# A Trainium2 transformer block: its first modulation formed in two column halves, with the first projection chunk started on eight of its sixteen input blocks

**Profiler page.** The page is one execution under the profiler, slowest core; times in us unless marked ns, Lnnn a source line. Parts: engine busy times, 40 slices in busy tenths (PEclk is TensorE's granted clock), DMA queues, the critical chain, the costliest instruction groups (busy, mean ns, idle before and its releaser), DMA issues.

```text
span 2253.8 us, 27464 instructions
## 1 busy us (share of the span) xinstructions
PE 1985.2 (88%) x9063; PEld 1184.8 (53%) x9063; DVE 1221.9 (54%) x1331; ACT 457.4 (20%) x685; POOL 115.8 (5%) x169
## 2 busy tenths in 40 slices
PE   2279989999998999799967999999999999989997
PEld 1248768767776877688853333333333333333332
DVE  6975646645545555533282555554555455544555
ACT  2132332232223222522120111111111111111111
POOL 2000000000001000020010000000000000000000
PEclk8589999999998999899977999999999999999998
DMA  8935435626453644472265999999999999999995
GB/s 333 393 134 179 168 110 196 209 70 215 168 178 107 212 160 173 153 243 96 108 238 236 411 412 409 406 408 400 402 406 411 403 406 401 406 400 402 401 414 238
DMA packets 134026, 631.96 MB, mean 280 GB/s; under 512 B 14128, under 2 KB 14232, under 8 KB 80336
## 3 DMA queue, kind: packets, MB, share of 16 engines
q1 hardware_dynamic: 126064, 598.78, 68.8%
q0 software_dynamic: 7904, 32.42, 4.3%
HBM read 628.49 MB, written 12.62 MB: 284 GB/s over the span
## 4 chain that ended last, share of the span: by engine, by line
PE 52%; DMA 33%; DVE 8%; issue 3%; ACT 2%; POOL 1%; SPq 1%; DVEq 0%; ACTq 0%; POOLq 0%
DMA m_raw<-in_w 31%; PE psum L1377 11%; PE psum L1379 11%; PE psum L1378 11%; PE psum L1632 8%; PE psum L1621 3%; DVE ada_acc L962 2%; PE psum L1660 2%; DMA ada_raw<-in_w_ada 2%; PE psum L1468 1%; PE psum L1408 1%; PE psum L1517 1%; PE psum L1505 1%; DVE h L1206 1%; PE psum L1389 1%
## 5 line engine op out<-in xcount | busy, mean ns | idle before, releaser
L1632 PE MATMUL psum<-m_raw,xT 128*64 128x512 f32 x1056 | 514.0, 606 | 69.6 <-DMA m_raw<-in_w 59.4
L1633 PE MATMUL psum<-m_raw,xT 128*64 128x512 f32 x1056 | 516.4, 608 | 0.0
L1377 PE MATMUL psum<-w_hi,act_hi 128*128 128x512 f32 x1152 | 462.5, 401 | 35.2 <-DVE w_lo L1008 25.8
L1379 PE MATMUL psum<-w_hi,act_lo 128*128 128x512 f32 x1152 | 452.4, 393 | 0.0
L1378 PE MATMUL psum<-w_lo,act_hi 128*128 128x512 f32 x1152 | 451.6, 392 | 0.0
L1307 DVE TENSOR_TENSOR x<-x,psum 128x1024 f32<-128x1024 f32 x264 | 322.0, 1221 | 204.0 <-PE psum L1621 203.9
L1008 DVE TENSOR_TENSOR w_lo<-w_raw,w_hi 128x1024 fp32r<-128x1024 f32 x144 | 176.2, 1224 | 270.4 <-ACT w_hi L756 267.5
L1632 PEld LDWEIGHTS psum<-m_raw,xT 128*64 128x64 f32 x1056 | 122.3, 136 | 323.4 <-issue 321.2
L1377 PEld LDWEIGHTS psum<-w_hi,act_hi 128*128 128x128 f32 x1152 | 218.5, 190 | 85.7 <-issue 31.8
L1379 PEld LDWEIGHTS psum<-w_hi,act_lo 128*128 128x128 f32 x1152 | 218.0, 189 | 47.0
L1378 PEld LDWEIGHTS psum<-w_lo,act_hi 128*128 128x128 f32 x1152 | 218.7, 190 | 44.4
(11 more groups left out here) (268 smaller groups left out, 1498.8 us busy)
## 6 DMA issues: line engine op xcount, KB each, us to landing
m_raw<-in_w SPq DMA_DIRECT2D x396, 1024.0 KB, 23.5
ada_raw<-in_w_ada SPq DMA_DIRECT2D x128, 512.0 KB, 3.5
w_raw<-in_w_in SPq DMA_DIRECT2D x112, 512.0 KB, 4.8
ada_raw<-in_w_ada SPq DMA_DIRECT2D x32, 1024.0 KB, 7.7
w_raw<-in_w_out SPq DMA_DIRECT2D x32, 512.0 KB, 4.1
x_st<-in_x POOLq DMA_DIRECT2D x4, 1024.0 KB, 8.7
x<-in_x POOLq DMA_DIRECT2D x4, 1024.0 KB, 9.7
h_dram<-h POOLq DMA_DIRECT2D x4, 1024.0 KB, 7.5
```

Source lines behind the costliest of these rows:

```text
L1377: mm(psum[:, t, :], act_hi[:, k, tok], wh, start=k == 0, stop=False)
L1379: m = mm(psum[:, t, :], act_lo[:, k, tok], wh, start=False, stop=k == KT - 1)
L1632: mu = mm(psum[0:SLOTS, 4, :], xT[:, k, :], m_raw[c][:, cols], start=k == 0, stop=k == KT - 1)
L1633: mv = mm(psum[SLOTS:P, 4, :], xT[:, k, :], m_raw[c + 1][:, cols], start=k == 0, stop=k == KT - 1)
```

**Starting point.**

- median of 3 runs: 2254.88 us (2254.75 to 2262.49)
- the profiled execution: 2255.42 us, span 2253.8 us
- PE busy: 1985.2 us (88%)
- DVE busy: 1221.9 us (54%)
- ACT busy: 457.4 us (20%)
- DMA: mean 280 GB/s; share of 16 engines 68.8% on the hardware queue

**Reference program.**

```python
mod = silu(c) @ w_ada + b_ada                       # c: (1, 2048), w_ada: (2048, 12288)
sh1, sc1, g1, sh2, sc2, g2 = split(mod, 6)
h = rms_norm(x, norm1_w) * (1 + sc1) + sh1          # x: (512, 2048)
z = h @ w_in                                        # (2048, 7176)
qa, ka, va, fa, qb, kb, vb, gb = split(z)           # fa: 8 columns, the forget gate
log_f = log_sigmoid(fa + forget_bias)               # its running sum is a bias of the attention scores
o_a = forgetting_attention(rms_norm(qa), rms_norm(ka), va, log_f)    # 8 heads of 128
o_b = rms_norm(retention(rotate(qb), rotate(kb), vb)) * silu(gb)     # 8 heads of 128
x = x + g1 * (concat(o_a, o_b) @ w_out)
h2 = rms_norm(x, norm2_w) * (1 + sc2) + sh2
out = x + g2 * hierarchical_moe(h2)                 # 32 experts, top 1 group, top 2 of its 8
```

**Modification.**

- The four groups of w_ada columns come in another order: shift and scale of columns 0 to 1023 (input blocks 0 to 7), then shift and scale of columns 1024 to 2047 (blocks 8 to 15). The first eight weight pieces of the first projection chunk are loaded between them, and rounded and split in between.
- x is normalized by ScalarE (`norm_x`), no longer by VectorE; the blocks are scaled by ScalarE too (`modulate`), in place of `scale_h`.
- TensorE runs each of the 16 blocks of the first projection chunk together with that block of the forget gate, and sums the last two groups of w_ada after block 7. The chain of the forget gate moves into the attention group's loop (weight pieces 9 to 14), ahead of the first scores.
- The remaining loads of w_ada in the first attention group are spread over 16 weight pieces, two by two, in place of 24. The loops over the column groups and over the two attention groups are written out.

```diff
-        def extra_pieces(c):
-
-            return 2 if c % 3 == 2 else 1
+        def first_chunk(g):
+
+            return WC if g == 0 else 0
+
+        def extra_pieces(g, c):
+
+            return 2 if g == 0 or c % 3 == 2 else 1
...
-            with sp.Fori(0, ADA0_GROUPS) as g:
-                for n in range(KT // 2):
-
-                    hold(sp, ada0_used, KT * g + 2 * n + 2)
-                    sp.dma_start(ada0_raw[:, n % ADA0_RING, :].rearrange("p (k n) -> p k n", k=2),
-                                 w_ada[:, 2 * n:2 * n + 2, bass.ds(ADA * g, ADA)]).then_inc(ada0_in[n % ADA0_RING], 16)
...
-            with sp.Fori(0, GROUPS) as g:
+            for g in range(ADA0_GROUPS):
+                m, a = g // 2, g % 2
+                for n in range(KT // 2):
+
+                    hold(sp, ada0_used, KT * g + 2 * n + 2)
+                    sp.dma_start(ada0_raw[:, n % ADA0_RING, :].rearrange("p (k n) -> p k n", k=2),
+                                 w_ada[:, 2 * n:2 * n + 2, D * a + ADA * m:D * a + ADA * (m + 1)]).then_inc(ada0_in[n % ADA0_RING], 16)
+                    if 8 * a + n in (5, 7, 9, 11):
+                        load_w(w_in, FOX_COL[0], 4 * m + (8 * a + n - 5) // 2, 0)
+
+            for g in range(GROUPS):
                 j = 0
-                for c in range(FOX_W):
+                for c in range(first_chunk(g), FOX_W):
                     load_w(w_in, FOX_COL[c // WC] + COLS * g, c, FOX_W * g)
-                    for _ in range(extra_pieces(c)):
+                    for _ in range(extra_pieces(g, c)):
...
+            pool.dma_start(ident[:, :], A["ident"]).then_inc(consts_in, 16)
             for t in range(2):
                 pool.dma_start(x_st[:, t, :], x_rows[t]).then_inc(x_in[t], 16)
-            pool.dma_start(ident[:, :], A["ident"]).then_inc(consts_in, 16)
...
+            def square_x(t):
+
                 act.wait_ge(x_in[t % 2], 16 * (t // 2 + 1))
                 if t > 0:
 
                     act.wait_ge(x_square, t)
                 act.activation(square_out[:, :], x_st[:, t % 2, :], ACT.Square, accum_out=ssq[:, t:t + 1]).then_inc(x_square, 1)
...
+            def norm_x(t):
+
+                act.wait_ge(x_rstd, t + 1)
+                act.activation(x_st[:, t % 2, :], x_st[:, t % 2, :], ACT.Copy, scale=rstd[:, t:t + 1]).then_inc(x_normed, 1)
+
+            def take_xt(t):
+
+                for q in range(4):
+                    act.wait_ge(xt_done, 4 * t + q + 1)
+                    act.activation(act32[:, 4 * q:4 * q + 4, P * t:P * (t + 1)],
+                                   psum[:, q, :].rearrange("p (k s) -> p k s", k=4), ACT.Copy).then_inc(xt_out, 1)
+
+            def modulate(m):
+
+                act.wait_ge(mod0_ready, m + 1)
+                act.wait_ge(xt_out, 4 + 4 * TT)
+                for k in range(8 * m, 8 * m + 8):
+                    act.activation(act32[:, k, :], act32[:, k, :], ACT.Identity, scale=mod_cols[:, 16 + k:17 + k],
+                                   bias=mod_cols[:, k:k + 1]).then_inc(h_scaled, 1)
+                    act.wait_ge(h_scaled, k + 1)
+                    act.activation(act_hi[:, k, :], act32[:, k, :], ACT.Copy).then_inc(act_rounded, 1)
...
+            square_x(0)
+            square_x(1)
+            norm_x(0)
+            norm_x(1)
+            take_xt(0)
+            square_x(2)
+            take_xt(1)
+            square_x(3)
+            norm_x(2)
+            norm_x(3)
+            take_xt(2)
+            take_xt(3)
+            act.wait_ge(f_in, 16)
+            act.activation(f_hi[:, :, :], f_raw[:, :, :], ACT.Copy).then_inc(f_rounded, 1)
+            for m in range(2):
+                for c in range(4 * m, 4 * m + 4):
+                    round_w(c, 0, 0)
+                modulate(m)
...
+                for c in range(first_chunk(g), FOX_W):
                     round_w(c, FOX_W * g, FOX_W // WRING * g)
+                    if g == 0 and c == 11:
+                        forget_log()
+                    if g == 0 and c == 13:
+                        forget_round()
...
-            with dve.Fori(0, ADA0_GROUPS // 2) as m:
-                for a in range(2):
-                    for k in range(KT):
-                        n = k // 2
-                        src = ada0_raw[:, n % ADA0_RING, ADA * (k % 2):ADA * (k % 2 + 1)]
-                        if k % 2 == 0:
-                            dve.wait_ge(ada0_in[n % ADA0_RING], 64 * m + 32 * a + 16 * (n // ADA0_RING + 1))
-                        if k == 0:
-
-                            dve.wait_ge(ada0_sum, 2 * m + a + 1)
-                            dve.tensor_scalar(ada0_acc[:, a, :], src, c_cols[:, 0:1], None, ALU.mult).then_inc(ada0_used, 1)
-                        else:
-
-                            dve.wait_ge(ada0_used, 2 * ADA0_RING + 2 * KT * m + KT * a + k)
-                            dve.scalar_tensor_tensor(ada0_acc[:, a, :], src, c_cols[:, k:k + 1], ada0_acc[:, a, :],
-                                                     ALU.mult, ALU.add).then_inc(ada0_used, 1)
-                        if k == 3:
-                            dve.wait_ge(x_rstd, 2 * m + a + 1)
-                            dve.tensor_scalar(x_st[:, a, :], x_st[:, a, :], rstd[:, bass.ds(2 * m + a, 1)], None, ALU.mult).then_inc(x_normed, 1)
...
-            for k in range(KT // 2):
-                scale_h(k)
-            dve.wait_ge(ada0_sum, 2 + 4)
-            chain(dve.tensor_tensor(mod_cols[:, 24:32], psum[:, 7, 0:8], vec_cols[:, 24:32], ALU.add))
-            chain(dve.scalar_tensor_tensor(mod_cols[:, 24:32], mod_cols[:, 24:32], 1.0, vec_cols[:, 104:112], ALU.add, ALU.mult))
-            for k in range(KT):
-                if k < KT // 2:
-                    scale_h(KT // 2 + k)
...
+            def mod0(m):
+
+                dve.wait_ge(ada0_sum, 2 + 2 * m + 2)
+                sh, sc = slice(8 * m, 8 * m + 8), slice(16 + 8 * m, 24 + 8 * m)
+                dve.tensor_tensor(mod_cols[:, sh], psum[:, 5 + m, 0:8], vec_cols[:, sh], ALU.add)
+                chain(dve.tensor_tensor(mod_cols[:, sc], psum[:, 5 + m, 8:16], vec_cols[:, sc], ALU.add))
+                dve.scalar_tensor_tensor(mod_cols[:, sc], mod_cols[:, sc], 1.0, vec_cols[:, 96 + 8 * m:104 + 8 * m],
+                                         ALU.add, ALU.mult).then_inc(mod0_ready, 1)
+
+            def split_h(k):
+
                 dve.wait_ge(act_rounded, k + 1)
                 dve.tensor_tensor(act_lo[:, k, :], act32[:, k, :], act_hi[:, k, :].bitcast(F32), ALU.subtract).then_inc(act_split, 1)
...
+            for g in range(ADA0_GROUPS):
+                a = g % 2
+                for k in range(KT):
+                    n = k // 2
+                    src = ada0_raw[:, n % ADA0_RING, ADA * (k % 2):ADA * (k % 2 + 1)]
+                    if k % 2 == 0:
+                        dve.wait_ge(ada0_in[n % ADA0_RING], 32 * g + 16 * (n // ADA0_RING + 1))
+                    if k == 0:
+
+                        dve.wait_ge(ada0_sum, g + 1)
+                        dve.tensor_scalar(ada0_acc[:, a, :], src, c_cols[:, 0:1], None, ALU.mult).then_inc(ada0_used, 1)
+                    else:
+
+                        dve.wait_ge(ada0_used, 2 * ADA0_RING + KT * g + k)
+                        dve.scalar_tensor_tensor(ada0_acc[:, a, :], src, c_cols[:, k:k + 1], ada0_acc[:, a, :],
+                                                 ALU.mult, ALU.add).then_inc(ada0_used, 1)
+                    if g == 0 and k == 7:
+                        take_vectors()
+                    if g == 1 and k in (5, 8, 11, 14):
+                        split_w((k - 5) // 3, 0)
+                    if g == 2 and k == 1:
+                        mod0(0)
+                    if g == 2 and 4 <= k <= 11:
+                        split_h(k - 4)
+                    if g == 3 and k in (2, 5, 8, 11):
+                        split_w(4 + (k - 2) // 3, 0)
+                    if g == 1 and k == 12:
+                        dve.wait_ge(f_rounded, 1)
+                        dve.tensor_tensor(f_lo[:, :, :], f_raw[:, :, :], f_hi[:, :, :].bitcast(F32), ALU.subtract).then_inc(f_split, 1)
+            mod0(1)
+            for k in range(KT // 2, KT):
+                split_h(k)
...
+                for c in range(first_chunk(g), FOX_W):
                     split_w(c, FOX_W * g)
-                    for _ in range(extra_pieces(c)):
+                    if g == 0 and c == 9:
+                        forget_gate()
+                    if g == 0 and c == 12:
+                        forget_sum()
+                    if g == 0 and c == 14:
+                        forget_rest()
+                    for _ in range(extra_pieces(g, c)):
...
-            with pe.Fori(0, ADA0_GROUPS // 2) as m2:
-                for a in range(2):
-
-                    pe.wait_ge(x_normed, 2 * m2 + a + 1)
-                    for q in range(4):
-                        pe.wait_ge(xt_out, 8 * m2 + 4 * a + q + 1)
-                        for j in range(4):
```

(150 more changed lines are left out.)

13 lines of the change are left out of this document (removed).

**After the run.** Change in run time: -0.60%.

| | before | after |
|---|---|---|
| median of 5 runs | 2254.88 us (2254.34 to 2262.49) | 2243.4 us (2240.76 to 2247.36) |
| ratio, 95% interval | | 0.9940 (0.9927 to 0.9954) |
| span of the profiled execution | 2253.8 us | 2245.8 us |
| DVE busy | 1221.9 us | 1210.5 us |
| ACT busy | 457.4 us | 474.4 us |

The change makes the kernel 0.6% faster. The kernel before is run again beside every changed kernel, and each ratio is to those runs, so it is not quite the ratio of the two medians. The profiled execution of the changed kernel is the slowest of its five (2247.36 us), so its span shows 8.0 us of the gain.

A forecast was written before the change was run, and what follows sets the result against it. The prediction took the kernel's head to be bound by VectorE's forming of the modulation, with TensorE idle. 20 us gained by the first chunk's end, less 2 us given back, led to 2237 us, range 2221 to 2250.

The forecast's parts named there:

- The head: From the modulation to the first projection chunk's end: blocks 0 to 7 overlapped, chunk ending at 170 us, 20 us gained.
- The clock at the restart: At block 8, behind the modulation: TensorE's matmuls run at the lower clock at first, 3 us allowed.
- The give-back: In the first attention group: VectorE does the same sums beside 16 pieces in place of 24, 2 us lost.
- The strongest counter-case: Both modulation halves: TensorE at lower clock, splits stop w_ada ring, attention group bound by VectorE; about 2268 us; slower 0.05.

The follow-up runs named there:

- the kernel with all remedies: Changed kernel with weight loads four and splits two pieces ahead, the queries' squares first and three w_ada buffers; ratio 0.9931 to the kernel before.

**Why the prediction was right in the head and wrong behind it.**

**Main cause.** The kernel is 0.6% faster (2243.4 us after 2254.88) because TensorE computes blocks 0 to 7 of the first projection chunk while VectorE still forms the second half of the modulation. With that overlap undone (and the split of pieces 4 to 7 moved behind the modulation with it), all else of the change kept, the kernel took 2263.03 us, 1.0029 times the kernel before, against 0.9940 with it: the overlap is worth some 20 us, and without it the change loses.

**The head was sized right.** The prediction put the first weight split at 59 us, the end of the modulation near 134, block 8 at 139 and the end of the chunk at 170. The trace has 61.5, 132.2 for the last sum of VectorE and 136.3 for the modulation ready to use, 138.6 and 168.4. Counting VectorE's work in order, and the wait for ScalarE behind the last tile of x, gave the 20 us; the first eviction moved from 186.9 to 165.6, by 21.3. One part of it was off without effect: VectorE was to reach the first split at 43 us and came at 51.4, as it had waited 14.5 us for w_ada loads, so its wait for ScalarE was 10.2 us and not 16; ScalarE set the time either way. That the marks agree within 2 us is in part luck, as over nine profiled kernels with the same program up to there the first split came at 58.2 to 58.6 us in four and at 61.4 to 61.6 in five (last section).

**The clock at the restart was near too.** The prediction allowed 3 us for block 8 at the lower clock. TensorE's eight blocks were done well before the modulation was, it idled 13.0 us up to 132.25, and the granted clock was 0.56 in 120 to 140 us. The matmuls of block 8 start 0.43 us apart and come to 0.23 us about 4.6 us later: ten of them at the lower of the two levels (1.2 and 2.4 GHz), which cost some 2 us. The Trainium skill, page "TensorE: Matmul & The Clock Gate", section "HAM oscillation — how this bites in real kernels", describes bursts of matmuls that start at the lower clock again after each wait; by that page, the trace agrees at this place.

**The give-back was the step that failed.** The prediction allowed 2 us for the first attention group, as VectorE does the same sums beside 16 weight pieces in place of 24; no row stood behind the 2 us. In the profiled execution it was 14.9 us: from the first eviction to the first row maximum the kernel took 94.0 us, where it had taken 79.1. In the two profiles 21.3 us won in the head are 8.0 us at the end, where 18 were forecast. The medians differ by 11.5 us (2243.4 us, forecast 2237); the profiled execution is the slowest of five, and how much of the 6.4 us that the median falls short is due to this step isn't shown. What the prediction had left out is the order. Three things crowd behind a chunk's end on VectorE, and TensorE runs out of split weights or normalized heads:

- The 32 sums of two w_ada groups start eight weight pieces later, two to a piece. The first group's sixteen are complete, and TensorE turns them (transposes the sum), at the end of the second chunk (217.2 us) and no longer in the middle of it. Before, VectorE took that group at 211.6 us and began the squares of the queries at 237.8 us; now the take is at 218.1 and the squares at 229.4, with the take, four sums, one weight split and two load waits directly ahead of them, at the moment when the queries are wanted.
- The forget gate's arithmetic stands ahead of the squares of the keys, and VectorE idled 12.0 us for it before 168.4: at the first eviction 2 of the 32 sums were done, where the kernel before had done 13.
- Each w_ada load waits for a sum, each weight load stands in the queue behind two of them, and ScalarE waits for the weight with the eviction behind it.

The changed kernel's VectorE at that place (start us, us, line, operation, idle before):

```profile
218.12 1.23 DVE L1082 TENSOR_REDUCE mod_sum<-psum 128x8 f32<-128x1024 f32 x1 [1.02 <-PE psum L1476]
...
223.24 1.22 DVE L1013 TENSOR_TENSOR w_lo<-w_raw,w_hi 128x1024 fp32r<-128x1024 f32 x1
...
229.39 0.68 DVE L1093 TENSOR_TENSOR sq<-zst 128x512 f32<-128x512 f32 x1
...
235.05 1.22 DVE L1013 TENSOR_TENSOR w_lo<-w_raw,w_hi 128x1024 fp32r<-128x1024 f32 x1
...
240.25 2.29 DVE L1103 TENSOR_TENSOR zst<-zst,rstd 128x2048 f32<-128x2048 f32 x1 [1.41 <-POOL rstd L633]
```

These two weight splits, at 223.2 and 235.1, start 11.8 us apart, where TensorE needs 5.6 us for a piece. ScalarE had waited 6.8 us for the load of the second piece and rounded it by 230.6; its split ran 4.4 us later, behind the squares. The Trainium skill, page "PSUM — Partial Sum Buffer", section "Engine vs sequencer instructions", says that the queues of ScalarE, VectorE and GpSimd are strictly first in, first out; the trace agrees, as the split of a rounded piece stays behind the squares that stand ahead of it.

**What shows it.** No single remedy was enough, as each moved TensorE's wait on. The table has the profiled execution of each kernel: the time to the first row maximum from the first eviction, and from TensorE's last matmul of the first chunk, and the ratio of the timed runs to the kernel before.

| | from first eviction | from last matmul | ratio |
|---|---|---|---|
| the changed kernel | 94.0 | 91.7 | 0.9940 |
| weight loads two pieces ahead | 92.9 | 90.6 | 0.9935 |
| three buffers for w_ada | 90.2 | 87.9 | 0.9913 |
| both | 90.2 | 87.9 | 0.9928 |
| half of the w_ada loads and sums left out | 86.0 | 83.7 | 0.9923 |
| splits two, loads four pieces ahead | 90.0 | 90.7 | 0.9948 |
| and the queries' squares put first | 87.1 | 87.9 | 0.9959 |
| and three buffers besides | 82.5 | 83.2 | 0.9931 |

In the last three kernels ScalarE rounds a weight piece right before the first eviction, so only the second column compares them with the others. With splits ahead TensorE waited 9.7 us for the queries, with the squares first 6.6 us for the softmax, and with everything together no wait of it in the stretch was over 1.1 us, at the same work of VectorE, 69.7 us. So 8.5 of the 14.9 us came back by order and buffers alone. With half of the loads and sums left out 8.0 us came back in the old order: the amount of work costs time as long as the order is this one.

**What stays open.** That the shorter stretch shortens the kernel isn't shown. The ratio doesn't follow it: the kernel with all remedies measured 0.9931 (0.9911 to 0.9950), the changed kernel 0.9940 (0.9927 to 0.9954), and squares first, with a shorter stretch, 0.9959. A gain of 8.5 us would be 0.0038. In the profiles of the kernel with all remedies and of the changed one the first row maximum is 12.8 us apart and the end 8.3 us, of which some 3 us come from the clock in the head (last section), not from the remedies. The shares of the three causes in the list above were not measured one by one, and no run moved VectorE's 12.0 us of idling for the forget gate, which the sums might have used.

**The strongest counter-case** was a TensorE at the lower clock through both halves, with the w_ada ring stopped and a time of 2268 us. It did not come: the granted clock was 1.00 from 100 to 120 us. But its last part, an attention group that waits for VectorE, is what took 13.3 of the 21.3 us in the two profiles.

**What to carry to other kernels.**

When work is moved ahead of a barrier, sum the head by each engine's order, and then ask what comes closer together behind it: side work that was spread over 24 pieces and is now spread over 16 also changes at which piece it ends. Here the end of its first half fell close to the moment when the same engine had to normalize the next operand. Measure such a stretch by its own marks, since a wait taken away can come back at the next tile. Take the marks on the engine that is to be kept busy: the first eviction is ScalarE's, and a remedy that reordered ScalarE moved the mark and looked 3 us better than it was. And a shorter stretch is a gain only when the whole time follows.

**What was not expected of the hardware.**

- ScalarE's scaling of a block with a scale and a bias per partition takes 802 ns for 128x512, the plain copy beside it 631 ns, and VectorE's form of the same scaling took 542 ns before. The Trainium skill, page "ScalarE: Activation LUTs", section "What ACT_TABLE_LOAD costs", gives about 93 ns for each operand that is a pointer per partition; by that page, two of them are 186 ns, an estimate from its figure, and the trace shows 171 between the two instructions.
- GpSimd's power of 128x16 elements takes 3.8 us, and VectorE waited 1.4 us behind it twice in the first attention group's projections; for one column it took 0.5 to 1.1 us in the head of the changed kernel and 0.6 to 1.9 in that of the kernel before.
- Executions of one and the same kernel differed by up to 15 us (2230.94 to 2245.57 us), so a gain of 10 us in one stretch can't be read from a few times. A part of this is the granted clock of TensorE while it isn't the bottleneck. In the profiles of the changed kernel and its eight edits the program is the same up to the first weight split. In five of them (the changed kernel's too) the clock from 53 to 56 us was 0.50, and the split came at 61.4 to 61.6 us; in four it was 0.95 to 1.00, and the split came at 58.2 to 58.6, since ScalarE is through with the last tile of x earlier. The changed kernel, then the one with the weight loads two pieces ahead:

```profile
56.06 3.65 PE L1416 MATMUL psum<-ident,x_st 128*128 128x128 f32 x16
```

```profile
54.28 1.95 PE L1421 MATMUL psum<-ident,x_st 128*128 128x128 f32 x16
...
58.19 1.23 DVE L1018 TENSOR_TENSOR w_lo<-w_raw,w_hi 128x1024 fp32r<-128x1024 f32 x1 [6.80 <-ACT w_hi L776]
```

  All that follows in the head moves with it: without splits ahead, the first eviction of the overlapped kernels came at 160.6 and 160.8 us in the one form and at 164.6 to 165.6 in the other.
